# First three tiles projected together during the w_in load, loads made to wait for TensorE's progress, and the normaliser's store moved

**Profiler page.** The page is one execution under the profiler, slowest core; times in us unless marked ns, Lnnn a source line. Parts: engine busy times, 40 slices in busy tenths (PEclk is TensorE's granted clock), DMA queues, the critical chain, the costliest instruction groups (busy, mean ns, idle before and its releaser), DMA issues.

```text
span 1146.9 us, 17805 instructions; the slowest of 8 cores (1126.8 to 1146.9 us)
## 1 busy us (share of the span) xinstructions
PE 942.0 (82%) x5623; PEld 516.0 (45%) x5710; DVE 501.6 (44%) x1044; ACT 452.6 (39%) x960; POOL 335.4 (29%) x554
## 2 busy tenths in 40 slices
PE   1230666799999799999999999168999999999994
PEld 0110333455555465555555556135644444444441
DVE  0100245466556356665656665011244444444433
ACT  2100344556655465575655645022232222222222
POOL 5110312344344334343333443022211121212201
PEclk9965768799999899999999999678999999999997
DMA  9999999639965953444444339797344353434310
GB/s 168 159 153 162 117 108 157 118 82 209 200 202 117 163 181 119 167 138 139 139 139 140 131 91 298 67 320 235 107 139 147 107 178 119 164 119 163 97 59 37
DMA packets 97984, 167.88 MB, mean 146 GB/s; under 512 B 16992, under 2 KB 77664, under 8 KB 89444
## 3 DMA queue, kind: packets, MB, share of 16 engines
q1 hardware_dynamic: 59476, 124.71, 36.6%
q0 software_dynamic: 38416, 42.03, 25.8%
HBM read 148.67 MB, written 60.07 MB: 182 GB/s over the span
## 4 chain that ended last, share of the span: by engine, by line
PE 65%; DMA 15%; another core or an unknown queue 5%; issue 5%; DVE 4%; POOL 3%; ACT 2%; SPq 0%; DVEq 0%; POOLq 0%; ACTq 0%
PE pb L194 57%; PE pb L220 5%; DMA AR<-w_in 4%; PE pb L217 4%; DMA hscr<-AR 3%; DMA gscr<-AR 3%; DMA o_Np<-AR 2%; ACT AR L476 2%; DVE AR L506 2%; DVE AR L496 2%; POOL AR L496 1%; DMA AR<-xp 1%; DMA AR<-sC 1%; DMA AR<-gscr 1%
## 5 line engine op out<-in xcount | busy, mean ns | idle before, releaser
L194 PE MATMUL pb<-AR 128*128 128x512 bf16 (+4 forms) x4229 | 839.4, 353 | 82.5 <-ACT AR L476 43.7
L194 PEld LDWEIGHTS pb<-AR 128*128 128x128 bf16 x4316 | 407.7, 100 | 450.4 <-issue 114.3
L476 ACT ACTIVATE AR<-pb 128x384 f32<-128x384 f32 (+4 forms) x379 | 193.5, 522 | 448.8 <-PE pb L194 225.1
L496 POOL TENSOR_TENSOR AR<-AR 128x1 f32<-128x1 f32 (+6 forms) x265 | 235.8, 895 | 220.5 <-ACT AR L476 125.6
L476 ACT ACTIVATE AR<-AR 128x1024 bf16<-128x1024 f32 (+2 forms) x255 | 170.7, 682 | 160.2 <-DVE AR L496 32.9
L496 DVE TENSOR_TENSOR AR<-AR 128x384 bf16<-128x384 f32 (+9 forms) x225 | 120.6, 548 | 146.2 <-ACT AR L476 105.3
L220 PE MATMUL pb<-AR 128*128 128x129 bf16 (+3 forms) x570 | 83.2, 258 | 56.1 <-POOL AR L530 47.8
L506 DVE SCALAR_TENSOR_TENSOR AR<-AR,pb 128x129 f32<-128x129 f32 (+1 forms) x162 | 60.6, 413 | 114.5 <-ACT AR L476 102.7
L502 POOL TENSOR_SCALAR AR<-AR 128x1 f32<-128x1 f32 (+1 forms) x102 | 24.3, 239 | 294.0 <-ACT AR L476 232.4
L506 DVE SCALAR_TENSOR_TENSOR AR<-AR 128x128 bf16<-128x128 f32 (+2 forms) x153 | 96.6, 652 | 29.8 <-POOL AR L496 23.3
L217 PE MATMUL pb<-AR 128*128 128x128 bf16 (+2 forms) x816 | 72.8, 226 | 36.9 <-ACT AR L476 23.5
(11 more groups left out here) (27 smaller groups left out, 138.1 us busy)
## 6 DMA issues: line engine op xcount, KB each, us to landing
AR<-wub SPq DMA_DIRECT2D x32, 1024.0 KB, 6.4
gscr<-AR SPq DMA_DIRECT2D x136, 128.0 KB, 5.5
AR<-gscr SPq DMA_DIRECT2D x17, 1024.0 KB, 5.7
hscr<-AR SPq DMA_DIRECT2D x17, 512.0 KB, 3.0
AR<-hscr SPq DMA_DIRECT2D x17, 512.0 KB, 3.8
AR<-xp SPq DMA_DIRECT2D x16, 512.0 KB, 6.8
AR<-w_up POOLq DMA_DIRECT2D x8, 1024.0 KB, 18.6
wdb<-w_down POOLq DMA_DIRECT2D x8, 1024.0 KB, 105.3
```

Source lines behind the costliest of these rows:

```text
L194: ins = e.matmul(out, l, r, start=(start and i == 0), stop=(stop and i == n - 1))
L476: return S.op("act", lambda e: e.activation(out=out, in_=in_, func=func, **kw), aps(in_, bias, scale), aps(out, accum), cost, TABLES.get(f ...
L496: return S.op(eng, lambda e: e.tensor_tensor(out=out, in0=in0, in1=in1, op=op), [in0, in1], [out], c)
```

**Timings so far.**

| | us |
|---|---|
| median of three runs (lowest to highest) | 1143.82 (1142.13 to 1146.56) |
| the profiled execution | 1148.44 |
| its span (slowest core, core 2) | 1146.9 |
| spans of the eight cores | 1126.8 to 1146.9 |
| PE busy in the span | 942.0 (82%) |
| DVE, ACT, POOL busy | 501.6, 452.6, 335.4 |
| w_in: issue to landing, least, median and most of 7 DMAs | 19.0, 51.6, 65.4 (issued at 1.6 to 7.1) |
| w_down: issue to landing, least, median and most of 8 DMAs | 98.0, 105.3, 114.8 (issued at 16.7 to 91.1) |

**Computes.**

```python
a = rmsnorm(h, norm_mix)
z = a @ w_in                                  # 1024 -> 3080 columns
u, vg, q, k, vm, o, zi, zf = jnp.split(z, SPLITS, axis=-1)
y_gm = _gmlp_mix(gelu(u), layernorm(gelu(vg), ...), gm_ws, gm_bs, gm_len)
hm, state = _mlstm(q, k, vm, ig, lf, state, ml_len)   # state: C, n (normaliser), m, chunk after chunk
y_ml = sigmoid(o) * rmsnorm(hm, ml_norm)
h = h + concatenate([y_gm, y_ml]) @ w_out
h = h + square(relu(rmsnorm(h, norm_ffn) @ w_up)) @ w_down
h = h + sigmoid(rmsnorm(h, norm_ple) @ w_ple_gate) * (pe @ w_ple_proj)
y = rmsnorm(h, norm_final)
```

**Patch.** The first four x tiles are loaded at the start. The stage_P of tiles 0, 1 and 2 is cut into its six parts, and the plan runs part 0 of the three tiles, then part 1, and so on; the tile of number 3 follows by itself, and tile 4 and later ones every 31 us of the plan from 96 (before: tile g at 20 + 31 g). For that the first three tiles get buffers of their own, in SBUF that w_up's ring and other buffers of stage_up use later. The loads of wsg, w_out, the sample state, w_up, w_down, w_pg and w_pp are made to wait for the last TensorE operation that stands before them in the plan. setup2 is split in three. The last n of the prompt is copied to a small tile, which POOL stores in the second half; before, SP stored it straight from the state tile CST at the end of the first half.

```diff
@@ Sched
+    def last_pe(self):
+
+        for o in reversed(self.ops):
+            if o.eng == "pe":
+                return [o]
+        return []
@@ build, buffers
+        NPC = Z.f32(4)
...
+        NE = 3
+        AT = [R.bf(8 * 128, "p (k n) -> p k n", k=8) for _ in range(NE)] + AT
+        U = [R.bf(512) for _ in range(NE)] + [U]
...
+        def b2(lst, g):
+            n = len(lst) - NE
+            return lst[g if g < NE else NE + (g - NE) % n]
@@ build, start
+        for t in TILES[1:4]:
+            S.dma(H1[t["g"]], t["x"])
@@ setup3 (out of setup2), load_wout
-            S.dma(wt8, wsg.rearrange("k p n -> p k n"), after=first)
+            S.dma(wt8, wsg.rearrange("k p n -> p k n"), after=lp)
...
-            load_cast(WOUT, w_out.rearrange("(k p) n -> p k n", p=128))
+        def load_wout():
+            load_cast(WOUT, w_out.rearrange("(k p) n -> p k n", p=128), after=S.last_pe())
@@ stage_P
-        def stage_P(t):
+        def stage_P(t, parts=(0, 1, 2, 3, 4, 5)):
...
+            for part in parts:
+                ps = proj((0, 512, 2560, 1024, 1536, 2048)[part], 512, bP.next())
+                if part == 0:
+                    act(b2(U, g), ps, AF.Gelu_apprx_tanh)
...
@@ stage_P1, load_state
-            if ty == 1:
-                S.dma(NCOL, snT.rearrange("h d j -> d h j"))
...
+        def load_state():
+            lp = S.last_pe()
+            for h in range(2):
+                S.dma(CSB3[h][:, :, 0:128], sC[:, h, :, :].rearrange("j d e -> d j e"), eng="pool", after=lp)
+            S.dma(NCOL, snT.rearrange("h d j -> d h j"), eng="pool", after=lp)
@@ stage_M1
                     for h in range(4):
                         S.dma(o_Cp[h], CST[:, h, 0:128])
-                    S.dma(o_Np.rearrange("h d -> d h"), CST[:, :, 128], allow_slow_non_contiguous=True)
+                    cp("dve", NPC, CST[:, :, 128])
@@ load_wu
-                load_cast(buf, w_up_v[:, :, c * 512:(c + 1) * 512])
+                load_cast(buf, w_up_v[:, :, c * 512:(c + 1) * 512], after=S.last_pe())
@@ the plan
-        events.append((T_A - 13.0, setup2, ()))
+        base[0] = dict(N=2.0, G=44.0, P1=45.0, M1=52.0, M2=62.0, B=84.0)
+        base[1] = dict(N=4.0, G=46.0, P1=50.0, M1=64.0, M2=76.0, B=90.0)
+        base[2] = dict(N=6.0, G=48.0, P1=56.0, M1=78.0, M2=90.5, B=104.0)
+        base[3] = dict(N=34.0, P=44.0, G=80.0, P1=82.0, M1=92.0, M2=106.0, B=119.0)
+        for g in range(4, 17):
+            T0 = 96.0 + T_TILE * (g - 4)
+            base[g] = dict(N=T0 - 14.0, P=T0, G=T0 + 8.0, P1=T0 + 13.0, M1=T0 + 24.0, M2=T0 + 45.0, B=T0 + 58.0)
...
+        events.append((7.0, setup2, ()))
+        events.append((24.5, setup3, ()))
+        events.append((39.0, setup4, ()))
+        events.append((26.0, load_wout, ()))
+        for part in range(6):
+            for g in range(3):
+                events.append((8.0 + 6.0 * part + 0.5 * g, stage_P, (TILES[g], (part,))))
...
@@ cast_second (so for w_down, w_pg and w_pp)
-                      eng="pool")
+                      eng="pool", after=S.last_pe())
...
+        def store_np():
+            S.dma(o_Np.rearrange("h d -> d h"), NPC, eng="pool", allow_slow_non_contiguous=True)
...
-            events.append((T_A + T_TILE * (6 + i * 0.7), cast_second, (i,)))
+            events.append((190.0 + 25.0 * i, cast_second, (i,)))
...
+        events.append((T_C + 40.0, store_np, ()))
```

More of the change, by code:

```diff
@@ L584, in build @@
         A2T = [Z.bf(8 * 128 * GN_T, "p (k n) -> p k n", k=8) for _ in range(2)]
+        R2_OFF = Z.off - 8 * 128 * GN_T * 2
         GS = [Z.bf(4 * 128 * GN_T) for _ in range(4)]
+        R2_END = Z.off
         WIN_W = Arena(WIN_OFF, RING_OFF)
@@ L640, in build @@
         CSTB = A.bf(4 * 130, "p (h e) -> p h e", h=4)[:, :, 0:129]
-        R = Arena(RING_OFF, P_OFF)
+        R = Arena(RING_OFF, RING_OFF + NRING * 8192)
         wtmp = R.f32(DM)
         wtb = R.bf(DM)
+        NE = 3
+        AT = [R.bf(8 * 128, "p (k n) -> p k n", k=8) for _ in range(NE)] + AT
+        U = [R.bf(512) for _ in range(NE)] + [U]
+        VN = [R.f32(512) for _ in range(NE)] + [VN]
+        QTOK = [R.bf(512) for _ in range(NE)] + [QTOK]
+        R = Arena(R2_OFF, R2_END)
+        KTOK = [R.bf(512, "p (h d) -> p h d", h=4) for _ in range(NE)] + KTOK
+        VAUG = [R.bf(4 * 130, "p (h e) -> p h e", h=4)[:, :, 0:129] for _ in range(NE)] + VAUG
+        SGM = [R.bf(512, "p (h e) -> p h e", h=4) for _ in range(NE)] + SGM
+        YT = [R.bf(8 * 128, "p (k t) -> p k t", k=8) for _ in range(NE)] + YT
+        R1 = Arena(RING_OFF + NRING * 8192, R2_OFF)
+        BIG1 = [R1.f32(512, "p (h s) -> p h s", h=4) for _ in range(NE)] + [BIG1]
         T01 = R.f32(256, "p (k n) -> p k n", k=2)
         MTF = R.f32(256, "p (k n) -> p k n", k=2)
+        def b2(lst, g):
+            n = len(lst) - NE
+            return lst[g if g < NE else NE + (g - NE) % n]
         C = Arena(P_OFF, SB_BYTES)
@@ L706, in build @@
                 t["k"], t["j"], t["gs"] = k, j, gscr[t["g"] * 128:(t["g"] + 1) * 128, :]
-        T_A = 20.0
         T_TILE = 31.0
-        T_C = T_A + T_TILE * 17 + 65.0
         T_CT = 19.0
@@ L749, in setup2, with setup3 @@
             memset("pool", QTD, 0.0)
+        def setup3():
+            lp = S.last_pe()
             wt8 = wtmp.rearrange("p (k n) -> p k n", k=8)
             wb8 = wtb.rearrange("p (k n) -> p k n", k=8)
-            S.dma(wt8, wsg.rearrange("k p n -> p k n"), after=first)
+            S.dma(wt8, wsg.rearrange("k p n -> p k n"), after=lp)
             for ty in range(2):
@@ L755, in setup2, with setup4 @@
                    T01[:, ty, :].unsqueeze(1).to_broadcast([128, 4, 128]), ALU.mult)
-            for k in range(8):
-                S.tr(PBB[7][:, k * 128:(k + 1) * 128], wb8[:, k, :], IDB)
+        def setup4():
+            wb8 = wtb.rearrange("p (k n) -> p k n", k=8)
+            S.pe([(PBB[7][:, k * 128:(k + 1) * 128], ("t", wb8[:, k, :], IDB)) for k in range(8)])
             cp("dve", WM, PBB[7][:, 0:1024].rearrange("p (k n) -> p k n", k=8))
-            load_cast(WOUT, w_out.rearrange("(k p) n -> p k n", p=128))
+        def load_wout():
+            load_cast(WOUT, w_out.rearrange("(k p) n -> p k n", p=128), after=S.last_pe())
         bP = Banks([1, 2])
@@ L774, in stage_N @@
             d = g % NSM
-            norm_T(small(d, 0, 1), small(d, 1, 1), small(d, 2, 1), H1[g % NH1], A_BF, AT[g % 2], GN_MIX, 0)
+            norm_T(small(d, 0, 1), small(d, 1, 1), small(d, 2, 1), H1[g % NH1], A_BF, b2(AT, g), GN_MIX, 0)
         def load_x(t):
-            if t["g"] > 0:
+            if t["g"] > 3:
                 S.dma(H1[t["g"] % NH1], t["x"])
-        def stage_P(t):
-            g = t["g"]; d2 = g % 2; d3 = g % 2
+        def stage_P(t, parts=(0, 1, 2, 3, 4, 5)):
+            g = t["g"]
             sm = lambda off, n: small(g % NSM, off, n)
-            at = AT[d2]
+            at = b2(AT, g)
             lhs = [at[:, kc, :] for kc in range(8)]
@@ L790, in proj @@
                 return ps
[L791 to L806, removed]
+            for part in parts:
+                ps = proj((0, 512, 2560, 1024, 1536, 2048)[part], 512, bP.next())
+                if part == 0:
+                    act(b2(U, g), ps, AF.Gelu_apprx_tanh)
+                elif part == 1:
+                    act(b2(VN, g), ps, AF.Gelu_apprx_tanh)
+                elif part == 2:
+                    act(TH, ps, AF.Tanh, scale=0.5)
+                    stt("dve", b2(SGM, g), TH.rearrange("p (h e) -> p h e", h=4), 1.0,
+                        MLGH.rearrange("p (h e) -> p h e", h=4), ALU.add, ALU.mult)
+                elif part == 3:
+                    cp("act", b2(QTOK, g), ps)
+                elif part == 4:
+                    act(b2(KTOK, g), ps.rearrange("p (h d) -> p h d", h=4), AF.Copy, scale=float(128 ** -0.5))
+                else:
+                    cp("dve", b2(VAUG, g)[:, :, 0:128], ps.rearrange("p (h d) -> p h d", h=4))
+                    ps_g = proj(3072, 8, bP.next())
+                    cp("dve", sm(64, 8), ps_g)
         def stage_G(t):
@@ L858, in stage_G @@
             for h in range(4):
-                act(BIG1[:, h, :], pm[:, h, :], AF.Exp, bias=gc[:, h:h + 1], scale=-1.0)
+                act(b2(BIG1, g)[:, h, :], pm[:, h, :], AF.Exp, bias=gc[:, h:h + 1], scale=-1.0)
         def stage_P1(t):
@@ L863, in stage_P1 @@
             sm = lambda off, n: small(g % NSM, off, n)
-            U_, VN_ = U, VN
+            U_, VN_ = b2(U, g), b2(VN, g)
             bt = bP1.next()
-            S.pe([(PBB[bt][:, h * 128:(h + 1) * 128], ("t", QTOK[:, h * 128:(h + 1) * 128], IDB)) for h in range(4)]
-                 + [(PBB[bt][:, 512 + h * 128:512 + (h + 1) * 128], ("t", KTOK[d3][:, h, :], IDB)) for h in range(4)])
+            S.pe([(PBB[bt][:, h * 128:(h + 1) * 128], ("t", b2(QTOK, g)[:, h * 128:(h + 1) * 128], IDB)) for h in range(4)]
```

(85 more changed lines are left out.)

**After the run.** Faster: a run takes 4.0% less time than it did.

The changed kernel takes 1099.68 us (median of 4 runs, 1094.92 to 1102.68) where the kernel before takes 1145.19: a ratio of 0.9602, 95% interval 0.956 to 0.9645, some 45 us less. The forecast was 1060 us, 1033 to 1095.

What follows compares the result with a forecast made beforehand. Outside the start and the hand-over, TensorE bounds the first half: its 586 us of work end at 678 us, hand-over at 690 instead of about 780. That is 90 us less, taken as 84: 1060 us, 1033 to 1095.

Steps and rivals of the forecast that it cites:

- the stall at the start: Start: TensorE idles 47.75 us for GpSimd, whose in-order queue stands at w_down and w_pg loads that also fill the DMA engines.
- the step at the hand-over of the two halves: Hand-over: with the copy, the 27.87 us wait for the normaliser's store goes; 10 to 15 us stay, ending at 690 us.
- a term of its sum: First half: TensorE's work, counted in the kernel before up to 760 us, is 586 us.
- The three tiles: Start: three tiles instead of one use the time in which w_in lands; some 33 us of work done by 75 us.
- The pace: First half after 75 us: 75 us at 67% (50 us), 200 us at 91% (182 us), remaining 321 us at 98% (328 us).
- The strongest way to the other side: Start: GpSimd and SyncE held, w_out and w_up late, 60 us more lost; about 1177 us; chance of slower 0.04.

**Why the prediction was wrong.**

The forecast was 1060 us (1033 to 1095), and the kernel took 1099.7. The prediction read the stall at the start rightly. What failed is the step at the hand-over of the two halves, and a term of its sum was too small.

**The main cause of the gain.** In the kernel before, TensorE idles for 47.75 us at the start, up to 123.18 us. The kernel became 45 us faster, within the error all of it because the loads of the second half's weights (eight of w_down, and w_pg and w_pp) no longer run there. Holding these ten loads alone, in the kernel before, gave 1100.6 us (ratio 0.965, some 40 us less), and the whole change without this hold gave 1141.8 us, the time of before. The mechanism shows on GpSimd's timeline of the kernel before:

```profile
84.44 0.92 POOL L374 DMA_DIRECT2D AR<-w_up  x1 [10.61 <-DMA AR<-w_out]
...
91.08 0.88 POOL L374 DMA_DIRECT2D wdb<-w_down  x1 [5.33 <-DMA AR<-w_up]
...
104.38 0.84 POOL L374 DMA_DIRECT2D wgb<-w_pg  x1 [11.82 <-DMA AR<-w_up]
...
118.82 0.66 POOL L374 DMA_DIRECT2D wpb<-w_pp  x1 [13.50 <-DMA wdb<-w_down]
119.39 1.38 POOL L496 TENSOR_TENSOR AR<-AR 128x512 f32<-128x512 f32 x1
```

GpSimd stands at one DMA issue after another, each until an earlier DMA has landed (by the program's own rule, the twelfth before it on that queue), and the layer norm's multiplication at 119.39 us, which the TensorE work of 123.18 us needs, comes behind them. With the ten loads alone held, the same multiplication starts at 56.26 us and the same four matmuls 49 us earlier:

```profile
73.99 0.59 PE L220 MATMUL pb<-AR 128*128 128x128 bf16 x4
```

The prediction took the stall for GpSimd's queue standing at these loads, and was right. It also named the DMA engines that they fill; how much of the gain comes from the queue and how much from the DMA engines, no run separates.

**The three tiles: credited with a part of the gain, worth nothing measurable.** The prediction let three tiles instead of one use the time in which w_in lands. They did: TensorE was busy for 45 of the first 80 us, against 21 before. But with only the ten loads held the time is the same within the error (ratios 0.9649 and 0.9602: a difference of some 5 us, give or take 9). The work that sets the pace next is the chain of the first tiles through the matrix memory, and until three tiles are through it w_up has nothing to work on. The first w_up matmul (384 columns), in the changed kernel and then in the kernel before with the loads held:

```profile
176.87 1.46 PE L194 MATMUL pb<-AR 128*128 128x384 bf16 x8 [1.02 <-DVE AR L503]
```

```profile
185.02 5.30 PE L194 MATMUL pb<-AR 128*128 128x384 bf16 x29
```

The projections ran earlier, and still w_up starts only 8 us earlier. What the projections did early is missing as filler between the steps of that chain. The windows show it, again the changed kernel first:

```profile
105.00:140.00 35.00, 21.47 (x124) 11.28 (x123) 18.75 (x61) 16.57 (x51) 8.19 (x17) 0.64 0.08 31
```

```profile
105.00:140.00 35.00, 28.94 (x164) 15.11 (x164) 16.92 (x39) 15.86 (x35) 8.90 (x15) 0.83 0.25 84
```

TensorE is busy for 21.5 of these 35 us with a mean granted clock of 0.64 (1 is full speed), against 28.9 at 0.83, and does 124 matmuls against 164. That this filler is the reason is read from the traces; no run tried it by itself.

**The sum: a term too small.** The prediction let TensorE finish the first half's work, 586 us of it, at 678 us. The pace came out, but by errors that cancel: 94.5 us of work were done by 150 us where 83 were allowed, and 172.9 in the next 200 us where 182 were. At 680.8 us, where TensorE's long idle time at the hand-over begins, 588.9 us were done. But 599.9 us of work stand before the second half, so 11 us were still to do. The prediction had counted the work of the kernel before up to 760 us, and 10.5 us of it lay between there and 781.97 us, where that kernel's second half begins. This term was some 14 us too small.

**The hand-over: the step that failed.** In the kernel before, a weight load on GpSimd's queue waits 27.87 us for the store of the last n (the normaliser), and TensorE idles behind it. The prediction held that, with n copied to a small tile that is stored in the second half, this wait goes, that 10 to 15 us of idle time stay, and that the second half starts at 690 us. It started at 724.15 us, 34 us later, with 32 us of TensorE idle on the way from 680.8 us. Of the 34 us some 20 are idle time that was to go, the larger part of the miss, and 14 the work above. The step was wrong twice.

First, the store was not late. It was issued at 666.21 us, right behind its copy, since the plan's time is only a priority and nothing made it wait. Its 512 elements of four bytes then travelled beside the matrix state's four stores, and GpSimd waited for those instead. They landed after 26.8 us on the slowest core and 21.2 in the mean of the eight, against 11.8 in the mean both with the normaliser's store left out and with it held back by a dependency. (In the kernel before, the normaliser's store is issued behind them, and there they land after 5.3 us in the mean with it and 4.0 without, no clear difference.) Another queue made no difference: with the store put back on SyncE's queue the ratio was 0.9643 against 0.9602, and GpSimd waited for it directly. The Trainium skill, page "DMA: Bandwidth & Descriptors", section "Issuing engines are not separate DMA queues", says that DMAs of all issuing engines run on the same 16 DMA engines and interleave. The trace agrees: with the store on GpSimd's queue, SyncE's stores landed after 21.2 us in the mean, without it after 11.8.

Second, the wait's length is not its worth. With the store left out of the kernel before, and the order of the compute engines untouched, the time fell by 13.7 us, where the wait for it is 27.9 us on the slowest core. On the other cores that wait is 14.9 to 23.8 us, 19.8 in the mean of the eight. In its place GpSimd then waits 3.4 to 8.5 us for the matrix state's store, 5.6 in the mean, which leaves 14 us; and the wait for the residual's store stays, 14.3 us in the mean against 15.3. TensorE's idle time behind ScalarE went from 32.2 to 17.0 us in the mean; the prediction had left 10 to 15.

In the changed kernel, leaving the store out gave a ratio of 0.9491 against 0.9602, some 13 us of the 27 that the prediction booked. Holding it back by a real dependency gave 0.9535, some 8 us, and this interval overlaps the changed kernel's. Besides, the second half itself took 369.2 us where it takes 364.9 in the kernel before; the sum had left it as it was, and no run asks why.

**The strongest way to the other side**, GpSimd and SyncE held so long that w_out and w_up come too late, did not come about: TensorE waited 0.3 us in all for w_up.

**What to carry to other kernels.**

A priority in a list scheduler orders what is ready; it delays nothing. If a store or a load is to be late, give it a dependency on the work that it should follow, and look in the trace at when it was issued. Loads that are not needed soon can do harm twice, in the DMA engines and in the in-order queue of the engine that issues them, where compute operations stand behind them. And before a wait is booked as a gain, look at the same wait on the other cores and at what is next in line: here 27.9 us on the slowest core were worth 13.7. And when work is counted up to a point in time, take the point where the next part begins.

**What the runs showed of the hardware.**

A store of 2 KB in 512 elements of four bytes took 17.1 to 28.8 us to land on the eight cores at the hand-over of the changed kernel, and 10.4 to 20.8 us, on the seven cores that show it, where it was held back into the second half. While it ran, the DMA engines moved little, though their records show them busy. In the kernel before, windows of 720 to 740 us, the last two columns being the DMA share and GB/s:

```profile
720.00:730.00 10.00, 2.05 (x15) 0.94 (x12) 0.93 (x3) 0.00 (x0) 0.00 (x0) 0.79 1.19 59
730.00:740.00 10.00, 0.00 (x0) 0.00 (x0) 0.00 (x0) 0.00 (x0) 0.00 (x0) 0.50 0.65 16
```

In the changed kernel the same happens from 685.0 to 692.5 us: a DMA share of 0.96 with 65 GB/s, between 211 GB/s in the 9 us before and 261 in the 7.5 us after. Without the store that kernel moved 287 to 314 GB/s in each 10 us from 670 to 700 us.

Why such elements take so long no run here shows; a contiguous form of the store was not tried.
